# Windowed prompt attention: from two score passes with keys on partitions to one with queries on partitions

### What does this kernel compute?

```python
DILATED_PATTERNS = ((128, 1), (512, 4), (2048, 16))      # (window, dilation)
SEQ, ATT_HEADS, ATT_HEAD_DIM = 2048, 8, 64

def dilated_attention_prompt(q, k, v, window, dil):
    # positions t = m*dil + r are split by residue r; in each strided subsequence the
    # query at m reads the keys m-n..m (n = window // dil = 128): own block of 128 + the one before
    ...
    s = jnp.einsum('bnirhe,bnjrhe->bnrhij', qb, kk) * (E ** -0.5)
    s = jnp.where(valid[None, :, None, None], s, -jnp.inf)
    m = jnp.max(s, axis=-1, keepdims=True)
    p = jnp.exp(s - m)
    den = jnp.sum(p, axis=-1)
    o = einsum(p, vv) / den
    return o, m + jnp.log(den)

def merge_dilations(outs, lses):                     # softmax over the three patterns
    w = jax.nn.softmax(jnp.stack(lses, axis=0), axis=0)
    return jnp.einsum('pbth,pbthe->bthe', w, jnp.stack(outs, axis=0))

# then: cat = [recurrent heads | attention heads] (2048 x 1024);  x + cat @ w_out
```

### What does the change do?

Keys no longer go on partitions. For each pair of heads POOL sorts q and k by residue once for dilation 4 and once for 16 (`sort`), so every tile is contiguous. The work is cut into 24 items for a pair, 96 in all (`attention_items`), each of two tiles of 128 queries and both heads. For an item:

- PE multiplies q by k (`scores`): the two heads lie on partitions 0 to 63 and 64 to 127 of the same buffers, so each product has 64 rows.
- DVE adds the mask, negates, and takes the smallest value in one operation (`masked`, which is two instructions), ACT takes the exponential with that value as its bias (`probs`).
- PE turns the weights by transposes (`turn`), DVE copies the first tile's out of PSUM and ACT the second's.
- PE multiplies by v (`weigh`): 65 columns, v and one of ones. DVE copies the result with the denominators into one of six buffers (`leave`), and SP stores it to a DRAM scratch `attp` with three patterns for each token.

PE's order is `turn(g)`, `scores(g+2)`, `weigh(g-1)`. The two passes, the maxima row, the bfloat16 masks and the accumulator are gone.

The output projection now loads the three parts of a tile (0.8 MB), DVE works out the weights of the patterns in 13 small instructions and one exponential on ACT (`merge_weights`), POOL scales and adds the parts (`merge`: 6 operations of 256 elements and 2 of 512), PE turns the rows (`turn_att`, 4 transposes), and ACT copies them into `catT` (`keep_att`). All this is done for tile `n+1` in the turn of tile `n`. The turns are unrolled. POOL writes the zeros once a pair's q and k are sorted.

```diff
@@ prompt_attention, POOL @@
+            def sort(c):
+                u = c % 2
+                pool.wait_ge(qk_loaded[u], 32 * (c // 2 + 1))
+                for p in (1, 2):
+                    for x in (q, k):
+                        d = DILATIONS[p]
+                        nc.gpsimd.tensor_copy(x[u][p][:].rearrange("e (r n) -> e r n", r=d),
+                                              x[u][0][:].rearrange("e (n r) -> e r n", r=d)).then_inc(sorted_ready, 1)
@@ prompt_attention, SP @@
+            def load(c):
+                u = c % 2
+                if c >= 2:
+                    sp.wait_ge(weighed, N * (c - 1))
...
+                sp.wait_ge(part_ready, g + 1)
+                sp.dma_start(to, part[:, g % STAGES]).then_inc(part_stored[g % STAGES], 16)
+
+            load(0)
+            load(1)
+            for g in range(ALL):
+                store(g)
+                if g % N == N - 1 and g // N + 2 < PAIRS:
+                    load(g // N + 2)
@@ prompt_attention, PE @@
+            def scores(g):
...
+                if g >= 2:
+                    pe.wait_ge(masked_ready, g - 1)
+                if p:
+                    pe.wait_ge(sorted_ready, 4 * c + 2 * p)
...
+                        last = nc.tensor.matmul(s_ps[g % 2][a][:, x, 0:n], q[u][p][h, at:at + P],
+                                                k[u][p][h, first:first + n], start=True, stop=True)
...
+            for g in range(ALL):
+                turn(g)
+                if g + 2 < ALL:
+                    scores(g + 2)
+                if g:
+                    weigh(g - 1)
@@ prompt_attention, DVE @@
+            def masked(g):
+                p, tiles = ITEMS[g % N]
+                dve.wait_ge(scores_done, g + 1)
...
+                if g >= STAGES:
+                    dve.wait_ge(part_stored[g % STAGES], 16 * (g // STAGES))
...
+                        last = nc.vector.tensor_tensor_reduce(
+                            w[:, g % 3, a, x, 0:n], s_ps[g % 2][a][:, x, 0:n], mask[:, 2 * P - n:], -1.0, 3e38,
+                            ALU.add, ALU.min, part[:, g % STAGES, x, PART - 2 + a:PART - 1 + a])
...
+            for g in range(ALL):
+                copy_first(g)
+                if g + 2 < ALL:
+                    masked(g + 2)
+                if g:
+                    leave(g - 1)
@@ project_out_and_route, PE @@
+            def turn_att(n):
+                pe.wait_ge(att_rows_ready, 2 * n + 2)
+                for c in range(PAIRS):
+                    last = nc.tensor.transpose(c_ps[:, c, :], att_rows[:, c].rearrange("p a e -> p (a e)"), ident[:])
+                last.then_inc(attT_filled, 1)
...
-            def body(n, u, r, past):
+            def body(n, u, r, past, ahead):
                 cT = buffers(n, u)[0]
                 pe.wait_ge(cat_in[u], 16 * r + 16)
+                if not (isinstance(n, int) and n == TILES):
+                    pe.wait_ge(attT_ready, n + 1)
...
+                if ahead:
+                    turn_att(n + 1)
                 if past:
                     post(n - 1, 1 - u, past - 1)
@@ project_out_and_route, POOL @@
+            def merge(n, u):
+                pool.wait_ge(weight_ready, n + 1)
...
+                for p in range(3):
+                    for a in range(2):
+                        o = parts[u][:, p, :, a * (ATD + 2):a * (ATD + 2) + ATD]
+                        last = nc.gpsimd.tensor_tensor(scaled_parts[:, p, :, a], o,
+                                                       weight[:, p, :, a:a + 1].broadcast_to([P, PAIRS, ATD]), ALU.mult)
@@ project_out_and_route, ACT @@
+            def body(n, u, r, past, ahead):
                 x1 = buffers(n, u)[1]
+                if ahead:
+                    pattern_weights(n + 1)
+                    act.wait_ge(o_done, 2 * n + 2)
+                    keep_att(n + 1, 1 - u)
                 act.wait_ge(x1_ready, 2 * n + 2)
@@ project_out_and_route, DVE @@
+            def body(n, u, r, past, ahead):
                 x = buffers(n, u)[1]
+                if ahead:
+                    merge_weights(n + 1, 1 - u, r + u)
                 dve.wait_ge(x_in[u], 16 * r + 16)
```

More of the change, by code:

```diff
@@ new lines, in probs @@
+            def probs(g):
+                p, tiles = ITEMS[g % N]
+                act.wait_ge(masked_ready, g + 1)
+                for x, tile in enumerate(tiles):
+                    n = keys_of(p, tile)[1]
+                    for a in range(2):
+                        of = w[:, g % 3, a, x, 0:n]
+                        last = nc.scalar.activation(of, of, ACT.Exp, scale=-1.0,
+                                                    bias=part[:, g % STAGES, x, PART - 2 + a:PART - 1 + a])
+                last.then_inc(probs_ready, 1)
@@ L1402, in project_out_and_route, with merged_turns @@
         block = ctx.enter_context(nc.Block())
+        def merged_turns(eng, body):
+            for n in range(TILES + 1):
+                body(n, n % 2, n // 2, past=min(n, 2), ahead=n < TILES - 1)
         def buffers(n, u):
@@ L1424, in body @@
                 else:
+                    if ahead and past:
+                        sp.wait_ge(scaled_parts_ready, n)
                     if past == 2:
```

514 lines of the change are left out of this document (218 added, 296 removed).

### Where does the old version spend its time?

The page is one execution under the profiler, slowest core; times in us unless marked ns, Lnnn a source line. Parts: engine busy times, 40 slices in busy tenths (PEclk is TensorE's granted clock), DMA queues, the critical chain, the costliest instruction groups (busy, mean ns, idle before and its releaser), DMA issues. The chain is left out here.

```text
span 4376.2 us, 37352 instructions
## 1 busy us (share of the span) xinstructions
PE 3851.5 (88%) x13143; PEld 2198.8 (50%) x13199; DVE 1887.6 (43%) x2779; ACT 673.2 (15%) x1113; POOL 359.8 (8%) x319
## 2 busy tenths in 40 slices
PE   8999999999968999999925997499999999999960
PEld 4545454545446777788811444244444444444420
DVE  5666666666653333333132334233333333333335
ACT  2222223232210111111100332000000000000013
POOL 0111111111020000000011000300000000000013
PEclk9999999999989888888857998699999999999985
DMA  6122221213135060600054232699999999999956
GB/s 250 58 90 75 75 90 66 99 55 110 50 92 182 1 211 1 200 12 10 1 146 139 106 122 73 228 336 335 335 335 335 335 335 335 335 335 335 335 201 236
DMA packets 358471, 765.95 MB, mean 175 GB/s; under 512 B 73002, under 2 KB 120300, under 8 KB 355708
## 3 DMA queue, kind: packets, MB, share of 16 engines
q1 hardware_dynamic: 310980, 628.55, 41.9%
q0 software_dynamic: 27616, 101.80, 5.9%
q10 hardware_dynamic: 19808, 34.68, 2.1%
HBM read 626.90 MB, written 205.00 MB: 190 GB/s over the span
## 5 line engine op out<-in xcount | busy, mean ns | idle before, releaser
L358 PE MATMUL z_ps<-w_in,xT 128*128 128x512 f32 x1904 | 860.7, 606 | 4.9 <-DMA w_in<-in_w_in_dram 4.8
L358 PEld LDWEIGHTS z_ps<-w_in,xT 128*128 128x128 f32 x1904 | 362.5, 195 | 423.0 <-issue 419.2
L1863 PE MATMUL g_ps<-w_gate,xT 128*128 128x512 f32 x1040 | 459.6, 595 | 0.8 <-DVE xT L1915 0.8
L1886 PE MATMUL y_ps<-w_down,hiddenT 128*128 128x512 f32 x1040 | 457.0, 592 | 1.3 <-DVE hiddenT L1920 1.3
L1870 PE MATMUL u_ps<-w_up,xT 128*128 128x512 f32 x1040 | 457.1, 592 | 0.0
L1863 PEld LDWEIGHTS g_ps<-w_gate,xT 128*128 128x128 f32 x1040 | 198.5, 191 | 251.0 <-issue 249.8
L1886 PEld LDWEIGHTS y_ps<-w_down,hiddenT 128*128 128x128 f32 x1040 | 197.6, 190 | 249.6 <-issue 249.6
L1035 DVE TENSOR_REDUCE peak<-a_ps 128x2 f32<-128x512 f32 (+3 forms) x160 | 104.5, 657 | 496.3 <-PE a_ps L937 496.3
L975 PEld LDWEIGHTS out_ps<-probs,v 128*128 128x128 f32 x1776 | 301.0, 247 | 27.8 <-issue 11.7
L975 PE MATMUL out_ps<-probs,v 128*128 128x32 f32 (+2 forms) x1776 | 310.7, 334 | 0.0
L1870 PEld LDWEIGHTS u_ps<-w_up,xT 128*128 128x128 f32 x1040 | 192.6, 190 | 217.5 <-issue 217.5
(11 more groups left out here) (298 smaller groups left out, 3837.5 us busy)
## 6 DMA issues: line engine op xcount, KB each, us to landing
w_gate<-in_w_expert_gate_dram SPq DMA_DIRECT2D x65, 2048.0 KB, 9.4
w_up<-in_w_expert_up_dram SPq DMA_DIRECT2D x65, 2048.0 KB, 8.2
w_down<-in_w_expert_down_dram SPq DMA_DIRECT2D x65, 2048.0 KB, 19.5
scratch_y_slots<-y ACTq DMA_DIRECT2D x65, 512.0 KB, 8.6
scratch_y_slots<-blank POOLq DMA_DIRECT2D x2, 16384.0 KB, 47.9
scratch_y_slots<-blank POOLq DMA_DIRECT2D x1, 15872.0 KB, 44.6
w_in<-in_w_in_dram SPq DMA_DIRECT2D x7, 2048.0 KB, 17.2
scratch_res<-xr SPq DMA_DIRECT2D x17, 512.0 KB, 2.7
```

Of the source, the lines that this page charges most:

```text
L358: last = nc.tensor.matmul(z_ps[(u + g) % 2][:], xT[:, u, t, :], w_in[:, t, Z_COLUMN[g]:Z_COLUMN[g] + 512], start=(t == 0), stop=(t == KT - 1))
L1863: last = nc.tensor.matmul(g_ps[u][:], xT[:, u, c, :], w_gate[:, u, c, :], start=(c == 0), stop=(c == KT - 1))
L1886: last = nc.tensor.matmul(y_ps[half][:], hiddenT[:, c, :], w_down[:, u, c, half * 512:half * 512 + 512], start=(c == 0), stop=(c == FT - 1))
```

### How long did it take before?

| | us |
|---|---|
| median of three runs | 4366.02 (4362.51 to 4382.42) |
| the profiled execution, its own span | 4376.2 |
| projection and recurrence | 0 to 1276 |
| prompt attention | 1276.2 to 2230.4 |
| sample tokens | 2230.4 to 2377 |
| output projection and routing | 2377 to about 2722 |
| slots, experts, combination | the rest |

### What happened to the run time?

Change in run time: -12.4%.

The changed kernel takes 3829.14 us (median of 4 runs, 3826.72 to 3831.22) against 4371.06 us of the kernel before, timed beside it (4362.51 to 4382.42): a ratio of 0.8759, 95% interval 0.8743 to 0.8775. The forecast was 3840, the range 3780 to 3945.

What follows compares the result with a forecast made beforehand. PE was taken to bound attention and the output projection. Attention saves 574 us (954 to 380) and the output projection loses 45, so 4366 - 529 = 3837, say 3840 us; range 3780 to 3945.

Steps and rivals of the forecast that it cites:

- PE bounds attention: Attention stage: PE, busy 891 of 954.2 us before, sets the time; after, over 85% busy in about 380 us.
- PE's 82.6 us a pair: Attention: scores 23.2 and 9.4, transposes 16.4, weighing 33.6 us per pair of heads; 330 us for four pairs.
- the section on a rule: Attention scores: matmuls of two heads on distinct row halves coincide, three pairs of eight, 35 us off: 3805 us, chance 0.25.
- the sum: The forecast added from rows without row-half overlap: 574 us saved in attention, 45 lost in output projection; 3840 us, chance 0.40.
- The 4 us that the sum gave DVE in small items: Attention's small items: DVE needs 2.35 us against PE's 2.24, adding 40 x 0.11 = 4 us.
- Start, first stall, end: Attention: 21 us before PE has full work, 7 us stall behind the second load, 8 us for end and barrier.
- Later loads: Attention: loads of pairs 2 and 3 stand ahead of stores for 19 us; loss 0 to 20, taken as 10 us.
- My rivals: PE's granted clock falls in small items (3915 us, chance 0.18) or for good throughout attention (4165 us, chance 0.07).
- The stage: Attention as a whole: 330 + 4 + 21 + 7 + 10 + 8 = 380 us, in place of 954.
- The loop: Output projection: turning, ACT's copy, routing, weights and POOL take 20.1 against 17.77 us a turn; 35 us lost over 15 turns.
- The start: Output projection's first tile: weights 2.5, POOL 6.8, turning and copy 1.3 us, uncovered; 10.6 us before PE can start.
- Slower: Slower than before: attention's part stores would have to land in 57 us throughout the stage; chance 0.02 or less.

Runs made afterwards that it cites:

- the run on one half: Scores of the second head read rows 0 to 63 like the first's, against the kernel with twelve buffers: four executions at 3837, 4021, 4037 and 4121 us.
- the order changed: Loop over heads put outside the loop over the item's two tiles in the scores, against the changed kernel: 3820.93 us, ratio 0.8736.

### Why was the prediction right, and where it was not?

- **PE bounds attention.** Right: with no waits PE is busy for 280 of 280 us.
- **PE's 82.6 us a pair.** 74.6 measured, 8 less, and the two parts of this difference were both wrong and partly cancelled. The row halves coincide, the mechanism that the section on a rule described. By the rule of the Trainium skill (TensorE: Matmul & The Clock Gate, Part 3: Packing small matmuls) it is this one, and the run on one half agrees: pairs 7 ns apart become singles 0.427 us apart at the half clock. It was mis-sized, though: four distances of an item's eight coincide and not three, and in small items too, so it is worth 16 us a pair and not the 9 of that section. Against it, the sum had put at nothing what PE loses wherever it goes over from one group of products to the next, about 0.1 us each time and 0.35 an item, 8 a pair: without the overlap the estimate from the rows is 91 us and not 82.6. The choice between the two was the wrong one; the number was spared by what the sum left out. Four pairs came out 32 us under the forecast.
- **DVE, ACT, POOL.** None bounds. The 4 us that the sum gave DVE in small items did not come: they last 2.12 us with PE busy throughout. The combined operation takes 0.421 us for 256 elements and 0.287 for 128, the row of the reduce; the fetch, 0.083. POOL's copies take 15.2 us a pair, and PE did not wait for them.
- **Start, first stall, end.** Weighing began at 1301.06 (1301 forecast); the first stall cost 6.1 us (7), the end 3.7 (8).
- **Later loads.** The waits of pairs 2 and 3 cost 9.3 and 9.1 us, and the items behind them 8 more, where I took 10 in all within 0 to 20. This term was too low by 16. The step that failed is "six buffers (26 us of large items) cover": a buffer is wanted again some 9 us after it was filled, so a load of 18 us shows in every pair that has one behind it, zeros or not. Both waits began before the zeros of their pair were issued (1418.95 and 1515.33).
- **The clock.** My rivals had it fall in small items, or for good. It fell after waits, for some 32 us in all: a step the sum does not have. PE's transposes, 0.97 of the 3.87 us of a full item, did not keep the clock from 1.00 over 280 us. (The turn that the forecast set beside them has 32 long matmuls, not 40.)
- **The stage.** It came out at 385.8 against 380 by luck: the overlap (65 us less), the changes between groups (33 more), the low clock (32 more) and the later waits (16 more) nearly cancelled, with DVE's 4 us, the start and the end making up the rest.
- **Output projection.** The loop was named rightly, and 20.1 us was 1.4 too long: POOL's part took 6.16 (6.8), the weights 2.0 (2.5), ACT's square to the end of the routing 9.1 (9.4). So the turns lost 10 us in place of 35. The start lost 10.3 (10.6), by the chain that the forecast named: weights, POOL, transposes and copy last from 1830.36 to 1840.62. What this chain stood behind, in both kernels, I misread afterwards: not w_out, which lands in 16 us once the other loads are out of its way, but ACT's loads of w_route.
- **Slower.** The landing of a store was 2.8 us in the median, 8.7 while zeros were written, far below the 57 that this needed.

### What carries over to other kernels?

When a change leaves PE the bound by a small margin, count the buffers against the longest time that a queue spends on something else, from the moment a buffer is filled to the first write of its next user: six buffers left some 9 us, a load took 18, and each wait was paid twice, once in itself and once in the clock behind it. Before an early instruction is moved, read what its engine's own queue is issuing ahead of it: an engine with DMAs to issue is busy in no column. Do not halve a time at 1.2 GHz to get the one at 2.4: 7.31 us became 3.90. And sum busy times of PE's groups only after scaling them to the window's.

### What was not expected of the hardware?

- Score instructions on rows 0 to 63 and 64 to 127 start 7 ns apart (13 with the order changed) and fill half the time, in float32, even when four of one half stand ahead of the other's; 256 columns by stride still double the distance (2.13 against 1.07 us to the first weighing product) and still coincide.
- Eight score instructions of 128 columns on one half take 1.09 us to the next group, on two halves 0.65, at the full clock; and each change from one group of products to the next costs about 0.1 us beside the distances.
- The granted clock stayed at 0.50 for 610 us in which PE never idled, in the slowest of four executions with the scores on one half of the rows, and stood at 1.00 for 280 us in the profiled one with both halves. In the changed kernel it fell to 0.50 after idle times of PE of 5.7 to 8.9 us, and after several of 0.6 to 1.3 us in a row, and stood there through 24 us of full work (1328 to 1352). In the kernel before it also fell with no such wait, among products of 32 columns. What decides between the levels stays open; the four executions of the one-half kernel ended at four different mean clocks.
- A DMA's issue on SP took 14.00 us behind a load in small packets while 16 MB of zeros were under way, where a store just before took 0.36 us.
